# Half-size products for the attention keys and the attention value rows in the first two layers of a hybrid model

## Chip, cores and metric

One core of one Trainium2 chip runs the kernel; it is one launch. The metric is the time of an execution on the device in microseconds (us), the median of several runs. All data are 32-bit floats. The engines are TensorE (PE, matmuls, with PEld for its weight loads), VectorE (DVE), ScalarE (ACT), GpSimd (POOL) and SyncE (SP, which issues most DMA transfers).

## What is computed

Two hybrid layers (attention, retention and a gated state attention side by side), then a third block with a linear recurrence, grouped attention and a mixture of experts. Batch 1, 256 tokens, width 1024. Of a layer:

```python
h = rmsnorm(x, norm_w)
proj = jnp.matmul(h, w_in)                      # 256 x 1024 times 1024 x 3336
(aq, ak, av, ag, bq, bk, bv, bg, cq, ck, cv, co, cg, ci, cf) = jnp.split(proj, cuts, axis=-1)
ya = moba_attention(split_heads(aq, A_HEADS), split_heads(ak, A_HEADS), split_heads(av, A_HEADS))
ya = merge_heads(ya) * jax.nn.silu(ag)          # 8 heads of 64, causal softmax with a slope per head
yb = head_norm(retention(...), ret_norm_w) * jax.nn.silu(bg)
qk = jax.nn.silu(causal_dwconv(jnp.concatenate([cq, ck], axis=-1), conv_w, conv_b))
yc = mlstm(q, k, v, i_pre, f_pre)               # gates from ci, cf
yc = head_norm(yc * jax.nn.sigmoid(co), mlstm_norm_w) * jax.nn.silu(cg)
x = x + jnp.matmul(jnp.concatenate([ya, yb, yc], axis=-1), w_out)
```

The change touches only how two pieces of `proj` are made, `ak` (keys) and `av` (values).

## The kernel before

The input projection is cut into nine groups of columns, numbered 0 to 8 (`IN_GROUPS`), in this order: gates and state output, state queries and keys, attention queries (group 2), attention keys (group 3), state values and output gate (group 4), attention values (group 5), attention gate, retention queries and keys, retention values and gate. Each group's 2 MB of weights come by one DMA of SP into one of six ring slots (L531); a slot is loaded again when PE has reported the end of the group that used it (`pj_ready`).

A group is made in one of two ways. As eight products: `project_T` (L1046) or `project` (L1053) run over eight slices of 128 of the width and two halves of the output, into one bank of PSUM for each half; ACT copies each half out (`used`). Or as seven products of half the size each (`seven_products`, L1165 in the form with tokens on the partitions, `ROW_FORM`, L1169 in the other), after Strassen and Winograd: the token and width halves of the activations are combined once a layer (`sum_rows`: S1 to S4), the four blocks of a group's weights are combined in place in the ring slot by DVE (`mix`: T3, T2, T1, T4, L1945 to L1954, each 128 x 1024), and the products M1, M3, M7, M6, M5, M2 and M4 are put together by ACT copies (`keep`) and DVE additions (`fold_most`, `fold_last`, L1967 and L1979). T3 is wanted before M7, T2 before M6, T1 before M5, and T4 and the corner C22 before M4. Before the change groups 1, 4, 7 and 8 of a layer and one group of the third block are made so.

Every engine has its own list of instructions in an order written out by hand, and they meet through semaphores that only count up; `seven`, `mixed_through`, `PJ_L` and `SC_L` work out the counts. Around the change the order is:

- PE: group 1, group 2, group 3 (`group(3, "T")`), a small turn of gate rows (L1216), group 4, then group 5 with the state scores (`c_scores`, L1058 and L1059) and the first attention scores (`a_scores(0)`, L1112) put between its matmuls, the state attention's sums (L1245), group 6, and group 7 (seven products again).
- DVE: mixes and folds of group 1, the convolution (L2008, L2011), the gate rows (L2021 to L2034, rows of 4 x 256), `gated(qkC)` (L1904), a copy (L2041), mixes and folds of group 4, the row bias of the state attention (L2049, L2052), a mask (L2057), `gated(cg)` (L1904), the scores times the bias (L2064), the first softmax (`a_softmax(0)`, L2073 to L2079; `a_normalise(0)`, L2084 to L2088), the state attention's division (from L2110), and on to group 7's mixes.
- ACT: copies of groups 2 and 3, and after the last gate row (argument 4, L2034) the row spread: four DMAs (L814) that copy row 8 of `rw`, one row of 256 for each of four heads, to all 128 partitions. L2049 waits for all four. Then the copies of group 4, the exponential of the row bias (L826) and the softmax's exponentials (L769).

Of the kernel before, what the change touches and what calls it, by code (L numbers as in the profile page):

```python
# [33 lines left out]
S = 256  # L34
# [37 lines left out]
SEVEN = {1: 0, 4: 1, 7: 2, 8: 3, 0: 0}  # L72
PER_LAYER = 4
FIRST_UNIT = {1: 2, 4: 8, 7: 14, 8: 16, 0: 2}
ROW_FORM = (4, 8)
MIX_ORDER = [(1, "T3"), (1, "T2"), (1, "T1"), (1, "T4"), (4, "T3"), (4, "T2"), (4, "T1"), (4, "T4"), (7, "T3"), (8, "T3"),
             (7, "T2"), (7, "T1"), (7, "T4"), (8, "T2"), (8, "T1"), (8, "T4")]
# [122 lines left out]
def build(nc, ins, out):  # L200
    consts_at = ins["consts_at"]
    ctx = ExitStack()
    with ctx:
# [81 lines left out]
        def u4_of(g):  # L285
            return mem4[:, 4 * S:5 * S] if g > 4 else mem3[:, 0:S]
# [5 lines left out]
        products_of = {1: rawC[:, :, 3:3 + S], 7: rawB}  # L292

        def corner(g, i, j):

            if g == 4:
                return eC[:, i, 0:S].rearrange("p (h d) -> p h d", d=HD) if j else vC[:, i, :, 0:HD]
            if g == 8:
                return vgB[:, i, S * j:S * (j + 1)].rearrange("p (h d) -> p h d", d=HD)
            return products_of[g][:, 2 * j:2 * j + 2, P * i:P * (i + 1)]  # L300
# [434 lines left out]
        def _(act):  # L735
# [13 lines left out]
            for l in range(DEPTH):  # L749
# [55 lines left out]
                for c in range(2):  # L805
                    b = unit(4 + c)
                    used(A(qkA[:, 2 * c:2 * c + 2, :], b[:, :].rearrange("p (c s) -> p c s", c=2), ACT.Copy, scale=SCALE))
                    if c == 0:
                        arg(3)
                        result(A(eg[:, :, :], qkC[:, :, :], ACT.Tanh, scale=0.5))  # L810
                arg(4)
# [3 lines left out]
                for c in range(2):  # L815
                    b = unit(6 + c)
                    used(A(qkA[:, 4 + 2 * c:6 + 2 * c, :], b[:, :].rearrange("p (c s) -> p c s", c=2), ACT.Copy))
# [5 lines left out]
                for pair in range(2):  # L823
                    act.wait_ge(wC_ready, l * C_HEADS + 2 * (pair + 1))
                    w = wC[:, 2 * pair:2 * pair + 2, :]
                    result(A(w, w, ACT.Exp, scale=-1.0))  # L826
                softmax_exp(0)
                for c in range(TC):
                    b = unit(10 + c)
                    used(A(vA[:, c, :], b[:, :], ACT.Copy))  # L830
# [200 lines left out]
        def _(pe):  # L1031
# [46 lines left out]
            for l in range(DEPTH):  # L1078
# [78 lines left out]
                def seven_products(g, l):  # L1157

                    a, m, e, f = banks_of(g)
                    s1, s2, s3, s4 = late_row_sums if g > 4 else row_sums  # L1160
                    hT0, hT1 = hT[:, :, 0:P], hT[:, :, P:S]

                    def product(name, b, w, moving, first=True):
# [7 lines left out]
                        return i.then_inc(product_ready, 1) if name in PRODUCTS else i.then_inc(pj_ready, 2)  # L1171

                    arrived(g % SLOTS, l * in_loads[g % SLOTS] + g // SLOTS + 1)
                    if g < 2:
                        pe.wait_ge(sc_used, l * SC_L)
                    elif g == 4:
                        pe.wait_ge(pj_used, l * PJ_L + 6)
                    elif g == 7:
# [5 lines left out]
                    pe.wait_ge(sums_ready, 8 * l + (7 if g > 4 else 3))  # L1184
# [1595 lines left out]
```

## Time and profile before

| | us |
|---|---|
| median of three runs (lowest, highest) | 1386.65 (1385.99, 1388.26) |
| the profiled execution | 1386.36 |
| its span, first to last instruction | 1384.1 |
| PE busy | 1183.9 (86%) |
| DVE busy | 678.2 (49%) |
| ACT busy | 209.6 (15%) |

The two layers fill about the first 335 us of the span, the experts the time from about 430 us on. In all views times count from the first instruction of the span. Busy time of PE counts each matmul from its start to a modelled end; neighbours overlap by a little, so what a stretch of work costs is best read from start to start. Each matmul of 32-bit floats stands twice in the counts (56 instructions are 28 matmuls).

### The profile page before, as it was taken

The numbers are of one execution on the slowest core, as the hardware profiler recorded it, in microseconds if no ns is written. First come the engines' busy times: TensorE is split into PE (matmuls) and PEld (weight loads), VectorE is DVE, ScalarE is ACT, GpSimd is POOL, SyncE is SP. The second block draws the span as 40 slices with busy tenths as digits, with TensorE's granted clock in tenths as the row PEclk, the third lists the DMA queues.
The fourth block names the chain that finished last, engine by engine and source line by source line (L and its number), as shares of the span: only waits on it lengthen the run. The fifth ranks groups of instructions, "written<-read, shape, count | busy, mean of one in ns | idle before, by whom it ended". The sixth has DMA issues, their size and how long they took to land.

```text
span 1384.1 us, 28310 instructions
## 1 busy us (share of the span) xinstructions
PE 1183.9 (86%) x10398; PEld 629.0 (45%) x10399; DVE 678.2 (49%) x1456; ACT 209.6 (15%) x475; POOL 49.4 (4%) x84
## 2 busy tenths in 40 slices
PE   7999999999999899966787879878899986878565
PEld 7868598775764343422332324333334432333222
DVE  4668474775887445433433534433453543334323
ACT  1223021221263011011010101101110110101001
POOL 0000000001002000000000000000000000000000
PEclk9999999999999999988998999999999999999979
DMA  9943188123726999999999999999979999999997
GB/s 351 285 145 106 50 302 190 68 93 110 269 79 209 400 404 413 431 429 428 429 428 429 427 429 426 429 425 429 428 314 430 428 429 429 429 429 429 429 429 309
DMA packets 63080, 467.85 MB, mean 338 GB/s; under 512 B 6849, under 2 KB 11709, under 8 KB 38461
## 3 DMA queue, kind: packets, MB, share of 16 engines
q1 hardware_dynamic: 58556, 462.49, 81.1%
q10 hardware_dynamic: 3856, 2.65, 2.3%
q0 software_dynamic: 624, 2.10, 0.5%
q8 instruction: 31, 0.51, 0.2%
q14 instruction: 13, 0.10, 0.0%
HBM read 465.12 MB, written 1.05 MB: 337 GB/s over the span
## 4 chain that ended last, share of the span: by engine, by line
PE 59%; DMA 32%; issue 3%; DVE 3%; ACT 1%; ACTq 1%; SPq 1%; POOL 0%; POOLq 0%; DVEq 0%
DMA ring<-in_w_up_dram 30%; PE bank L1524 18%; PE bank L1046 7%; PE bank L1555 6%; PE bank L1053 5%; PE bank L1169 5%; PE bank L1165 4%; PE bank L1268 3%; DMA ring<-in_w_down_dram 2%; PE bank L1572 2%; PE bank L1505 2%; PE bank L1468 1%; PE bank L1536 1%; PE bank L1327 1%; ACTq L988 1%
## 5 line engine op out<-in xcount | busy, mean ns | idle before, releaser
L1524 PE MATMUL bank<-ring,mem 128*32 128x512 f32 x2688 | 380.4, 659 | 120.9 <-DMA ring<-in_w_up_dram 98.1
L1524 PEld LDWEIGHTS bank<-ring,mem 128*32 128x32 f32 x2688 | 104.3, 119 | 304.1 <-issue 247.3
L1555 PE MATMUL bank<-ring,mem 128*32 128x256 f32 x2560 | 155.1, 382 | 4.8 <-DMA ring<-in_w_down_dram 4.3
L1003 ACT ACTIVATE const<-bank 64x512 f32<-64x512 f32 x46 | 27.3, 594 | 795.4 <-PE bank L1524 795.4
L2649 DVE TENSOR_TENSOR mem<-bank,const 64x512 f32<-64x512 f32 x45 | 30.7, 683 | 224.5 <-PE bank L1524 224.5
L1555 PEld LDWEIGHTS bank<-ring,mem 128*32 128x32 f32 x2560 | 75.4, 109 | 73.3 <-issue 26.8
L1046 PE MATMUL bank<-ring 128*128 128x256 f32 x448 | 98.6, 380 | 0.0
L1524 PE MATMUL bank<-x_mem,mem 128*32 128x512 f32 x256 | 70.9, 704 | 30.0 <-DMA ring<-in_w_up_dram 30.0
L1046 PEld LDWEIGHTS bank<-ring 128*128 128x128 f32 x448 | 84.5, 190 | 12.2 <-issue 1.0
L2643 DVE TENSOR_TENSOR mem<-bank,const 128x256 f32<-128x256 f32 x45 | 19.3, 428 | 142.5 <-PE bank L1505 142.5
L1572 PE MATMUL bank<-mem,cg 32*128 32x256 f32 x784 | 70.0, 425 | 5.0 <-DVE mem L2696 4.9
L1053 PE MATMUL bank<-ring 128*128 128x512 f32 (+2 forms) x192 | 67.4, 505 | 1.5 <-DVE ring L1863 1.3
L2690 DVE COPY cg<-bank 128x256 f32<-128x256 f32 x48 | 20.4, 424 | 86.8 <-PE bank L1572 86.8
L1505 PE MATMUL bank<-xn,vC 128*32 128x256 f32 x784 | 54.2, 389 | 0.2 <-DVE vC L2468 0.2
L721 POOL COPY mem<-x_mem 128x256 f32 x48 | 19.2, 400 | 898.6 <-PE bank L1555 445.5
L1524 PEld LDWEIGHTS bank<-x_mem,mem 128*32 128x32 f32 x256 | 18.2, 125 | 72.1 <-issue 36.9
L2659 DVE SCALAR_TENSOR_TENSOR mem<-const 64x512 f32<-64x512 f32 x45 | 49.3, 1096 | 1.6
L1169 PE MATMUL bank<-ring 128*128 128x128 f32 x432 | 49.6, 275 | 0.0
L1169 PEld LDWEIGHTS bank<-ring 128*128 128x128 f32 x432 | 49.0, 192 | 0.8 <-issue 0.7
L1053 PEld LDWEIGHTS bank<-ring 128*128 128x128 f32 x192 | 37.2, 199 | 26.1 <-issue 20.3
L1572 PEld LDWEIGHTS bank<-mem,cg 32*128 32x128 f32 x784 | 31.1, 182 | 34.3 <-issue 32.8
L2696 DVE COPY mem<-bank 128x256 f32<-128x256 f32 x48 | 20.4, 424 | 49.3 <-PE bank L1555 49.3
(452 smaller groups left out, 1429.0 us busy)
## 6 DMA issues: line engine op xcount, KB each, us to landing
ring<-in_w_up_dram SPq DMA_DIRECT2D x64, 2048.0 KB, 28.6
ring<-in_w_gate_dram SPq DMA_DIRECT2D x54, 2048.0 KB, 32.1
ring<-in_w_down_dram SPq DMA_DIRECT2D x53, 2048.0 KB, 26.8
ring<-in_w_in_dram SPq DMA_DIRECT2D x19, 2048.0 KB, 14.0
x_mem<-in_w_gate_dram SPq DMA_DIRECT2D x10, 2048.0 KB, 31.9
x_mem<-in_w_down_dram SPq DMA_DIRECT2D x10, 2048.0 KB, 28.9
ring<-in_w_out_dram SPq DMA_DIRECT2D x6, 2048.0 KB, 14.5
ring<-in_w_in_dram SPq DMA_DIRECT2D x2, 1056.0 KB, 6.6
```

What stands on the lines that cost most here:

```text
L1003: A(u_sb, UB[2 * T:4 * T, :], ACT.Copy).then_inc(ex["uc"], 1)
L1046: i = mm(b[:, S * j:S * j + S], w[:, k, P * (c + j):P * (c + j + 1)], hT[:, k, :], start=(k == 0), stop=(k == KC - 1))
L1053: i = mm(b[:, 0:n], hT[:, k, P * c:P * (c + 1)], w[:, k, 0:n], start=(k == 0), stop=(k == KC - 1))
L1165: i = mm(b[:, 0:S], moving[:, k, :], w[:, k, :], start=(first and k == 0), stop=(k == 3), skip_group_check=True)
L1169: i = mm(b[:, P * j:P * (j + 1)], w[:, k, P * j:P * (j + 1)], moving[:, k, :], start=(first and (j, k) == (0, 0)), stop=(k == 3), skip_gro ...
L1268: mm(PJ[2 * c + h][:, :], lhs[:, P * c:P * (c + 1)], w_out[h][:, k, :], start=first, stop=False)
L1505: i = mm(pairs_of(dst[quarter[q], 0:QD]), chosen[:, c, :], contracted(xn[:, c, :], q), start=(c == 0), stop=(c == TC - 1), skip_group_chec ...
L1524: i = mm(gate_up_bank(q), xT[:, at:at + T], w[q // 2][:, c, 512 * (q % 2):512 * (q % 2 + 1)], start=(h == 0 and c == 0 and not begun), sto ...
L1555: i = mm(YB[quarter[q], 0:QD], hT_sb[:, at:at + T], w[:, c, cols_of[q]], start=(h == 0 and c == 0), stop=(h == 1 and c == 3), skip_group_c ...
L1572: i = mm(OUT[2 * c + q // 2][:, half], gT[quarter[q], P * c:P * (c + 1)], y_sb[quarter[q], :], start=False, stop=False, skip_group_check=True)
L2649: tt(g_sb, GB[0:2 * T, :], gate_bias, ALU.add).then_inc(ex["gc"], 1)
L2659: stt(out=chunked(h_sb), in0=natural(tanh_g), scalar=1.0, in1=natural(u_sb), op0=ALU.add, op1=ALU.mult).then_inc(ex["h"], 1)
```

## The change

Groups 3 and 5 of both layers become seven products: `SEVEN`, `PER_LAYER`, `FIRST_UNIT`, `ROW_FORM` and `MIX_ORDER` take them in, with group 3 in the other form and group 5 in row form, and both use the early sums of the activations. On DVE the four mixes of group 3 stand between the gate rows, its folds around `gated(qkC)`; group 5's mixes stand between group 4's folds and the row bias work, its T4 and folds ahead of the first softmax and its last fold behind it. ACT's copies of keys and values are replaced by `keep_first` and `keep_corner`. On PE the state scores stand behind M1 of group 5, and `a_scores(0)` behind M5; groups 3, 4, 5 and 6 wait for the corners of the group before that shares their banks.

```diff
--- before.py
+++ after.py
@@ -69,12 +69,13 @@
...
 
-SEVEN = {1: 0, 4: 1, 7: 2, 8: 3, 0: 0}
-PER_LAYER = 4
-FIRST_UNIT = {1: 2, 4: 8, 7: 14, 8: 16, 0: 2}
-ROW_FORM = (4, 8)
-MIX_ORDER = [(1, "T3"), (1, "T2"), (1, "T1"), (1, "T4"), (4, "T3"), (4, "T2"), (4, "T1"), (4, "T4"), (7, "T3"), (8, "T3"),
-             (7, "T2"), (7, "T1"), (7, "T4"), (8, "T2"), (8, "T1"), (8, "T4")]
+SEVEN = {1: 0, 3: 1, 4: 2, 5: 3, 7: 4, 8: 5, 0: 0}
+PER_LAYER = 6
+FIRST_UNIT = {1: 2, 3: 6, 4: 8, 5: 10, 7: 14, 8: 16, 0: 2}
+ROW_FORM = (4, 5, 8)
+MIX_ORDER = [(1, "T3"), (1, "T2"), (1, "T1"), (1, "T4"), (3, "T3"), (3, "T2"), (3, "T1"), (3, "T4"),
+             (4, "T3"), (4, "T2"), (4, "T1"), (4, "T4"), (5, "T3"), (5, "T2"), (5, "T1"), (5, "T4"),
+             (7, "T3"), (8, "T3"), (7, "T2"), (7, "T1"), (7, "T4"), (8, "T2"), (8, "T1"), (8, "T4")]
 PRODUCTS = {name: n + 1 for n, name in enumerate(("M1", "M3", "M7", "M6", "M5", "M2"))}
...
@@ -283,18 +284,20 @@
...
         def u4_of(g):
-            return mem4[:, 4 * S:5 * S] if g > 4 else mem3[:, 0:S]
+            return mem4[:, 4 * S:5 * S] if g > 5 else mem3[:, 0:S]
 
...
             return PJ[n], PJ[n + 1], *((PJ[2 - n], PJ[3 - n]) if g > 4 else (SC[0], SC[1]))
-        products_of = {1: rawC[:, :, 3:3 + S], 7: rawB}
+        products_of = {1: rawC[:, :, 3:3 + S], 3: qkA[:, 4:8, :], 7: rawB}
 
...
                 return eC[:, i, 0:S].rearrange("p (h d) -> p h d", d=HD) if j else vC[:, i, :, 0:HD]
+            if g == 5:
+                return vA[:, i, S * j:S * (j + 1)].rearrange("p (h d) -> p h d", d=HD)
             if g == 8:
...
@@ -808,13 +811,12 @@
...
                         result(A(eg[:, :, :], qkC[:, :, :], ACT.Tanh, scale=0.5))
+                keep_first(3, l)
                 arg(4)
...
                     act.dma_start(wC[:, h, 0:S], rw[h:h + 1, 8, :].unsqueeze(1).to_broadcast([1, P, S])).then_inc(row_spread, 16)
-                for c in range(2):
-                    b = unit(6 + c)
-                    used(A(qkA[:, 4 + 2 * c:6 + 2 * c, :], b[:, :].rearrange("p (c s) -> p c s", c=2), ACT.Copy))
+                keep_corner(3, l)
                 keep_first(4, l)
...
@@ -824,10 +826,11 @@
...
                     result(A(w, w, ACT.Exp, scale=-1.0))
+                keep_first(5, l)
+                keep_corner(5, l)
+                act.wait_ge(kept, seven(KEPT, l, 5, "C11"))
+                act.sem_inc(pj_used, 2)
                 softmax_exp(0)
-                for c in range(TC):
-                    b = unit(10 + c)
-                    used(A(vA[:, c, :], b[:, :], ACT.Copy))
                 softmax_exp(1)
...
@@ -1154,10 +1157,10 @@
...
 
-                def seven_products(g, l):
+                def seven_products(g, l, behind={}):
 
                     a, m, e, f = banks_of(g)
-                    s1, s2, s3, s4 = late_row_sums if g > 4 else row_sums
+                    s1, s2, s3, s4 = late_row_sums if g > 5 else row_sums
                     hT0, hT1 = hT[:, :, 0:P], hT[:, :, P:S]
...
@@ -1168,22 +1171,32 @@
...
                                        start=(first and (j, k) == (0, 0)), stop=(k == 3), skip_group_check=True)
-                        return i.then_inc(product_ready, 1) if name in PRODUCTS else i.then_inc(pj_ready, 2)
+                        i.then_inc(product_ready, 1) if name in PRODUCTS else i.then_inc(pj_ready, 2)
+                        if name in behind:
+                            behind[name]()
 
...
                         pe.wait_ge(sc_used, l * SC_L)
+                    elif g == 3:
+                        pe.wait_ge(kept, seven(KEPT, l, 1, "C11"))
+                        pe.wait_ge(folded, seven(FOLDED, l, 1, "C21"))
                     elif g == 4:
+                        pe.wait_ge(kept, seven(KEPT, l, 3, "C11"))
+                        pe.wait_ge(folded, seven(FOLDED, l, 3, "C21"))
                         pe.wait_ge(pj_used, l * PJ_L + 6)
+                    elif g == 5:
+                        pe.wait_ge(kept, seven(KEPT, l, 4, "C11"))
+                        pe.wait_ge(pj_used, l * PJ_L + 10)
                     elif g == 7:
...
                     product("M1", a, weights_of(g, 0, 0), hT0[:, 0:4, :])
-                    pe.wait_ge(sums_ready, 8 * l + (7 if g > 4 else 3))
+                    pe.wait_ge(sums_ready, 8 * l + (7 if g > 5 else 3))
                     product("M3", m, weights_of(g, 1, 1), s4)
-                    pe.wait_ge(sums_ready, 8 * l + (8 if g > 4 else 4))
+                    pe.wait_ge(sums_ready, 8 * l + (8 if g > 5 else 4))
                     pe.wait_ge(mixed, mixed_through(l, g, "T3"))
...
@@ -1205,9 +1218,7 @@
...
                 group(2, "T")
-                pe.wait_ge(kept, seven(KEPT, l, 1, "C11"))
-                pe.wait_ge(folded, seven(FOLDED, l, 1, "C21"))
-                group(3, "T")
+                seven_products(3, l)
                 pe.wait_ge(act_res, l * RES_L + 4)
...
@@ -1223,18 +1234,16 @@
...
 
-                slot, n = 5 % SLOTS, IN_GROUPS[5][1]
-                arrived(slot, l * in_loads[slot] + 1)
-                b, w = pj(10), slot_cols(slot, n)
-                project(b, w, 0, n, range(2))
-                pe.wait_ge(folded, seven(FOLDED, l, 4, "C21"))
-                pe.wait_ge(tr_used, l * TR_L + 7)
-                c_scores(range(C_HEADS))
-                project(b, w, 0, n, range(2, KC)).then_inc(pj_ready, 1)
-                pe.wait_ge(pj_used, l * PJ_L + 8)
-                a_scores(0)
-                group(5, "tok", (1,))
-                pe.wait_ge(pj_used, l * PJ_L + 10)
+                def state_scores():
+                    pe.wait_ge(folded, seven(FOLDED, l, 4, "C21"))
+                    pe.wait_ge(tr_used, l * TR_L + 7)
+                    c_scores(range(C_HEADS))
+
+                def first_scores():
+                    pe.wait_ge(pj_used, l * PJ_L + 8)
+                    a_scores(0)
+
+                seven_products(5, l, {"M1": state_scores, "M5": first_scores})
                 pe.wait_ge(sc_used, l * SC_L + 4)
...
@@ -1245,6 +1254,8 @@
...
                     i.then_inc(sc_ready, 1)
+                pe.wait_ge(kept, seven(KEPT, l, 5, "C11"))
+                pe.wait_ge(folded, seven(FOLDED, l, 5, "C21"))
                 group(6, "T", (0,))
...
@@ -1988,6 +1999,7 @@
...
                 fold_last(1, l)
+                mix(3, l, "T3")
                 v.wait_ge(params_in, 16 * N_PARAM_LOADS)
...
@@ -2025,16 +2037,21 @@
...
                 st.do(v.reciprocal(rw[:, 6, :], rw[:, 6, :]))
+                mix(3, l, "T2")
                 st.do(tt(rw[:, 5, :], rw[:, 5, :], rw[:, 6, :], ALU.mult))
...
                 st.do(v.tensor_tensor_scan(rw[:, 6, :], rw[:, 7, :], rw[:, 5, :], 0.0, ALU.mult, ALU.add))
+                mix(3, l, "T1")
                 st.do(tt(rw[:, 7, :], rw[:, 0, :], rw[:, 6, :], ALU.subtract))
...
                 arg(tt(rw[:, 2, :], rw[:, 6, :], rw[:, 8, :], ALU.add))
+                mix(3, l, "T4")
+                fold_most(3, l)
 
...
                 gated(qkC[:, :, :], eg[:, :, :], qkC[:, :, :]).then_inc(qkC_ready, 1)
+                fold_last(3, l)
 
...
@@ -2043,6 +2060,7 @@
...
                 fold_most(4, l)
+                mix(5, l, "T3")
                 fold_last(4, l)
...
@@ -2050,6 +2068,7 @@
...
                     ts(wC[:, h, 0:S], wC[:, h, 0:S], acol[:, h:h + 1], 0.0, ALU.subtract, ALU.max).then_inc(wC_ready, 1)
+                mix(5, l, "T2")
                 result(7)
...
@@ -2058,6 +2077,7 @@
...
                 st.go(gated(cg[:, :, 0:256], eC[:, :, 256:512], cg[:, :, 0:256]))
+                mix(5, l, "T1")
                 for h in range(C_HEADS):
...
@@ -2101,7 +2121,10 @@
...
 
+                mix(5, l, "T4")
+                fold_most(5, l)
                 a_softmax(0)
+                fold_last(5, l)
                 a_normalise(0)
...
```

## Rows read from the trace of the kernel before

**Rows 1.** Windows, both layers: stretch, us; busy PE, PEld, DVE, ACT, POOL; clock, DMA.

```profile
59.98:172.80 112.82, 112.82 (x564) 79.43 (x563) 73.55 (x150) 23.57 (x64) 4.62 (x3) 1.00 0.36 103
223.32:336.00 112.68, 112.68 (x563) 79.32 (x561) 74.38 (x154) 24.30 (x66) 6.19 (x4) 1.00 0.30 87
```

**Rows 2.** Timeline of PE, layer 0: start us, us, engine, line, tiles, count.

```profile
18.98 12.67 PE L1169 MATMUL bank<-ring 128*128 128x128 f32 x112
...
31.93 27.79 PE L1046 MATMUL bank<-ring 128*128 128x256 f32 x128
...
59.98 12.35 PE L1165 MATMUL bank<-ring 128*128 128x256 f32 x56
72.17 1.88 PE L1053 MATMUL bank<-ring 128*128 128x512 f32 x4
73.98 0.71 PE L1058 MATMUL bank<-x_mem 64*128 64x256 f32 x4
...
75.59 5.42 PE L1053 MATMUL bank<-ring 128*128 128x512 f32 x12
...
81.80 7.13 PE L1053 MATMUL bank<-ring 128*128 128x512 f32 x16
88.77 2.79 PE L1245 MATMUL bank<-vC,x_mem 128*128 128x65 f32 x24
```

**Rows 3.** Timeline of DVE, layer 0: mix and last fold, group 1.

```profile
21.04 1.23 DVE L1948 TENSOR_TENSOR ring<-ring 128x1024 f32<-128x1024 f32 x1 [1.53 <-PE bank L1169]
...
31.76 0.42 DVE L1967 TENSOR_TENSOR mem<-bank,mem 128x256 f32<-128x256 f32 x1 [2.36 <-PE bank L1169]
```

**Rows 4.** Timeline of DVE: steps of the gate chain, layers 0 and 1.

```profile
46.31 1.68 DVE L2027 RECIPROCAL x_mem<-x_mem 4x256 f32<-4x256 f32 x1
...
50.79 0.41 DVE L2034 TENSOR_TENSOR x_mem<-x_mem 4x256 f32<-4x256 f32 x1
...
210.76 0.41 DVE L2034 TENSOR_TENSOR x_mem<-x_mem 4x256 f32<-4x256 f32 x1
```

**Rows 5.** View of line L814, the row spread, layers 0 and 1.

```profile
L814 ACTq DMA_DIRECT2D x_mem<-x_mem x4: 596/618/1547, 51.2 to 53.2; - x4
...
DMA to landing us min/median/max: 7.2/13.7/20.0
...
L814 ACTq DMA_DIRECT2D x_mem<-x_mem x4: 477/668/1621, 211.2 to 213.1; - x4
...
DMA to landing us min/median/max: 8.0/14.3/19.0
```

**Rows 6.** Timeline of DVE from L2049 on, layer 0; L2049 of layer 1.

```profile
73.15 0.87 DVE L2049 TENSOR_SCALAR x_mem<-x_mem,small 128x128 f32<-128x128 f32 x4 [0.28 <-DMA x_mem<-x_mem]
...
78.19 1.94 DVE L2064 SCALAR_TENSOR_TENSOR x_mem<-bank,x_mem 128x384 f32<-128x384 f32 x4
81.90 0.55 DVE L2073 SCALAR_TENSOR_TENSOR x_mem<-const,bank 128x384 f32<-128x384 f32 x1 [1.77 <-PE bank L1112]
...
87.21 0.35 DVE L2088 TENSOR_SCALAR x_mem<-x_mem,small 128x256 f32<-128x256 f32 x1
91.66 0.23 DVE L2110 COPY small<-bank 128x4 f32<-128x4 f32 x2 [4.11 <-PE bank L1245]
...
236.12 0.86 DVE L2049 TENSOR_SCALAR x_mem<-x_mem,small 128x128 f32<-128x128 f32 x4
```

**Rows 7.** Timelines of DVE and PE, layer 0: T1 and M2 of group 7.

```profile
113.72 1.22 DVE L1951 TENSOR_TENSOR ring<-ring 128x1024 f32<-128x1024 f32 x1
...
116.95 3.74 PE L1169 MATMUL bank<-ring 128*128 128x128 f32 x32
```

**Rows 8.** Timeline of PE, then windows, at the third block's start.

```profile
337.56 1.09 PE L1075 MATMUL bank<-const,xn 128*128 128x128 f32 x8 [1.27 <-DVE xn L2219]
339.48 4.42 PE L1053 MATMUL bank<-ring 128*128 128x256 f32 x12 [0.83 <-DVE ring L1863]
...
340.00:342.00 2.00, 2.00 (x6) 1.57 (x5) 1.39 (x3) 0.00 (x0) 0.70 (x1) 0.50 1.07 402
```


## Prediction

> **What bounds the kernel now.** I read four views in this order. The table of windows over most of either layer shows TensorE (PE) busy for all of 112.82 and 112.68 us, at full clock, with the DMA engines at about a third [rows 1]. So here a microsecond of PE is a microsecond of the layer, as long as nobody makes PE wait. The same row of work in layer 1 stands 163.34 us after that of layer 0 (223.32 against 59.98 [rows 1]); I use that offset to carry PE times from one layer to the other. PE's timeline [rows 2] gives the prices. VectorE (DVE) is busy 73.55 of the 112.82 us, but not evenly, so its timeline has to be read at every place where PE will now ask it for something [rows 3, 4, 6, 7]. Last I read the row spread, the four transfers that ScalarE (ACT) issues at L814 and DVE needs at L2049 [rows 5]: in layer 0 DVE sits idle for its landing (0.28 us, released by a DMA), in layer 1 it landed some 4 us early (213.1 + 19.0 = 232.1, used at 236.12) [rows 5, 6].
>
> **PE's saving.** Groups 2 and 3 (keys) take 27.79 us, 13.9 each; seven products in the same form, group 1, take 12.67 [rows 2]: 1.2 us saved on group 3. Half of group 5 runs from 81.80 to 88.77, 6.97 us, so the group costs 13.94; seven products in row form, group 4, go from 59.98 to 72.17, 12.19 [rows 2]: 1.75 saved. That is 3.0 us a layer, 6.0 in all, if every new wait is covered.
>
> **New work on DVE and ACT.** Each group brings DVE four mixes of 1.23 us and five folds of 0.42 [rows 3], 7 us a group. ACT loses four copies and gets six smaller ones; it is busy for 23.57 us of 112.82 [rows 1], so this is covered. Renumbered counts and other banks cost nothing by themselves. On SP, the load into a ring slot still waits for the end of the group that used it; those loads (output weights) are needed 50 us later.
>
> **Group 3, where the mixes fall into the gate chain.** The state attention's gate rows are a chain of small DVE steps, L2021 to L2034, whose end lets ACT issue the row spread. The change puts T2 after L2027 and T1 after L2031, so both stand ahead of L2034. T4, the folds and the last fold stand behind it, in time in which DVE is idle today for PE.
> Layer 0: group 3's first product starts at 31.93 + 13.9 = 45.8. In group 1 the first mix that needs a product starts 2.06 us after the group's start (21.04 against 18.98 [rows 2, 3]), so T2 may start at 47.9; L2027 ends at 47.99 [rows 4]. No wait: the chain grows by two mixes, 2.5 us, and L2034 ends at 53.7 instead of 51.2. PE needs T2 at 51.2 and T1 at 53.0 (three and four products of 1.79 in); they are ready at 49.3 and 52.1. T4 and three folds are ready at 56.3, and the last product starts at 56.6: just covered.
> Layer 1: the chain ran 159.97 us after that of layer 0 (210.76 against 50.79 [rows 4]), 3.4 us earlier by PE's clock. So L2027 ends at about 207.95, while T2 must wait for a product until 47.9 + 163.3 = 211.2. The rest of the chain is queued behind it, and L2034 ends at 211.17 + 5.6 = 216.8.
> Group 4 now shares banks with group 3 and waits for its last fold, which in group 1 ended 13.2 us after the start (32.18 against 18.98 [rows 2, 3]): 59.0. That uncovers 0.4 us, so group 4 starts at 59.05 instead of 59.98.
>
> **The row spread decides group 5.** From the first issue to the last landing it takes 53.2 + 20.0 - 51.2 = 21.9 us in layer 0 and 213.1 + 19.0 - 211.2 = 20.9 in layer 1 [rows 5]. Issued 2.5 and 5.6 us later, it lands at 75.6 and 237.75. Without it DVE would be ready for L2049 when group 4's last fold is done, 0.93 earlier than today: 72 and 235.2. So L2049 is 2.5 and 1.6 us later than now, and call its start S. Behind L2049 hang the rest of the mixes and folds of group 5 and the first softmax:
> today L2064 ends at 80.13, S + 6.98 [rows 6]. T2 goes mostly into the gap in which DVE waits for ACT (+0.1), T1 into full time (+1.25): S + 8.35. T4 and four folds take 2.85: S + 11.2. From the softmax's start to the end of its scaling, today 81.90 to 87.56 [rows 6], 5.66: S + 16.8. The last fold fits in the wait for ACT. Then comes L2110, which today waits 4.11 us for PE [rows 6], and from there DVE is dense.
> PE meanwhile: group 5 starts at 59.05 + 12.19 = 71.25; with c_scores (73.98 to 75.59 [rows 2]) and three products it is at its fourth at 78.05. That needs T2 (78.9) and ACT's copy of the second product, behind its exponentials (79.45): 1.4 us of waiting. The fifth needs T1, S + 6.45 = 82.05: 0.9. The first scores need L2064: 0.2. L1245 then starts at S + 12.85 = 88.5 against 88.77: the 3 us are gone, 0.3 is left. In layer 1: 250.6 against 252.1, 1.5 left.
>
> **Then DVE is late for group 7.** L2110 starts at 92.4 instead of 91.66 in layer 0 (+0.75) and 254.55 instead of 255.0 in layer 1 (-0.45). From it to the end of group 7's T1, 113.72 + 1.22 = 114.94 [rows 7], DVE is one row after the other, with a single pause for a POOL step that moves along. PE starts M5, the product that needs it, one product before M2: 116.95 - 1.79 = 115.16 [rows 7], only 0.2 us later. So T1 sets PE there: +0.6 us against today in layer 0, -0.6 in layer 1. Behind that DVE waits for PE again, PE has no gaps in which to lose or win time, and the rest moves as a block.
>
> **Sum.** +0.6 - 0.6 = 0.0 on the profiled run's 1386.36 us (span 1384.1 and 2.3 around it); the median of the three runs is 0.3 higher, so 1386.7.
>
> **What the trace doesn't show.** The spread in its new neighbourhood: bounds are the fastest and the slowest parts of today's two. The first head landed after 7.2 or 8.0 us, the other three in 14.7 (4.9 each) or 12.9 (4.3 each) [rows 5], so 20.1 to 22.7 us from the first issue; I take each layer's own sum. Below: -1.8 and -0.8 us for the two layers, above +0.8 and +1.8. After a wait PE may restart slower than at once; as DVE sets the end of group 7, up to 1 us a layer of that is covered, and I take 0.
>
> All four heads read partitions 0 to 3. The Trainium skill, SBUF — State Buffer, section "Door 1: The DMA port swizzle", says that these partitions share one port of 27.2 GB/s. By that, 128 KB a head would take 4.8 us whatever runs beside it; 4.9 agrees, 4.3 is quicker than the page allows and stands as measured. By the page the spread would take about 21.3 us in both layers (an estimate, with its 2 us of fixed cost), and the sum would be -0.3 instead of 0.0.
>
> **Rivals.**
> *The spread is quicker in layer 1*, because it is issued 7 us after the weight load of L531 that ran beside it and that load is nearly done. Then it could land by 235.2 and layer 1 would keep its 2.9 us: 1383.8. For it: three heads took 12.9 there, not 14.7. Against: it needs 2.55 us less than today, more than the lower bound gives. Chance 0.12.
> *PE stays the bound in both layers*, the spread and the mixes covered: -2.95 a layer, 1380.8. Against: a DMA row stands ahead of L2049 already today, and two mixes are put ahead of its issue. Chance 0.06.
> *The spread is longer, and the kernel slower.* Place: L2049 in both layers. Price: each microsecond past 75.6 or 237.75 goes through L2064, the softmax and L2110 to group 7's T1, one for one. It decides from 1.4 us a layer; the upper bound gives 2.6, 1389.3, and any slow restart comes on top. For it: a second weight load and the first output weights run beside it in layer 0. Against: the same queue is full beside it today. Chance 0.12.
> *The clock falls after group 5's waits.* In the third block idle times of 1.27 and 0.83 us at 336 to 339.5 are followed by a stretch at 0.50, 1.2 GHz [rows 8]; layer 0 gets 1.4 and 0.9 within 4 us. At half clock for some 3 us PE loses 1.7, of which DVE's lateness covers about 0.5: 1387.9. Chance 0.10.
>
> **How the numbers follow.** Forecast 1386.7 with 0.60, the rivals as given. A measurement of this kernel can tell about 0.2%, 2.8 us, from no change: bounds 1383.9 and 1389.4. Faster: PE's rival and most of layer 1's, with a little of the forecast's own spread, 0.14. Slower: most of the longer spread and a little of the others, 0.12. The range leaves out the far rivals: 1383.9 to 1389.2.
>
> **What would show it.** In the changed profile: group 3 as 112 instructions in about 12.7 us; L2034's counterpart 2.5 and 5.6 us later; DVE's row at L2049 idle 3 to 4 us (layer 0) and about 2 (layer 1) for the DMA; PE waiting inside group 5 for ACT's copy and DVE's T1, and before group 7's fifth product for DVE by about 1 us; L2110 no longer waiting for PE. It is wrong if L2049 waits for a fold instead of the DMA, or if PE has no wait before that fifth product.

## The result, and the profile after

The changed kernel takes 1389.63 us (median; 1384.81 to 1392.39) against 1386.04 (1384.09 to 1389.55) for the kernel before, measured beside it: ratio 1.0025, 95% interval 1.0017 to 1.0032. It is slower, by 3.6 us (1389.63 - 1386.04). The profiled execution took 1390.14 us, with a span of 1388.0.

First the page's line of busy times, then a table of windows: layer 0 from the start of group 1 to the same point of layer 1, and layer 1 from there to the first product of the third block. Columns: stretch, us; busy PE, PEld, DVE, ACT, POOL; clock, DMA.

```profile
PE 1182.0 (85%) x10542; PEld 640.5 (46%) x10543; DVE 704.7 (51%) x1492; ACT 209.7 (15%) x479; POOL 49.5 (4%) x84
...
20.54:183.56 163.02, 160.79 (x929) 129.45 (x928) 116.02 (x225) 33.50 (x84) 5.18 (x4) 1.00 0.57 179
183.56:342.48 158.92, 154.09 (x882) 123.82 (x881) 111.25 (x219) 34.36 (x86) 6.49 (x4) 0.98 0.42 122
```

Before, the same two stretches took 163.34 us (the offset of [rows 1]) and 155.24 (182.32 = 18.98 + 163.34, to 337.56 [rows 2, 8]). So layer 0 won 0.3 us and layer 1 lost 3.7; the sum, 3.4, is close to the 3.6 between the medians. (The two profiled executions differ by 3.9 us in span: the changed one also reached group 1 1.6 us later, and took 1.0 us less behind the two layers.) In layer 1 the clock is not 1.00 throughout. PE's busy time fell by 1.9 us (from 1183.9), not by the 6.0 that the smaller products save.

PE's timeline says where. The rows of layer 0 answer to those of [rows 2] and [rows 7]; the rows that begin with 210.32 are layer 1. The 64 instructions at 60.76 and 226.88 are group 4 (56) and M1 of group 5.

```profile
47.30 12.67 PE L1172 MATMUL bank<-ring 128*128 128x128 f32 x112
59.90 0.41 PE L1227 MATMUL bank<-const,x_mem 4*128 4x4 f32 x4
60.76 14.05 PE L1168 MATMUL bank<-ring 128*128 128x256 f32 x64 [0.45 <-DVE mem L1978]
...
82.73 1.99 PE L1168 MATMUL bank<-ring 128*128 128x256 f32 x8 [0.64 <-DVE ring L1962]
...
116.30 2.05 PE L1172 MATMUL bank<-x_mem,ring 128*128 128x128 f32 x16 [0.52 <-DVE ring L1962]
...
210.32 12.67 PE L1172 MATMUL bank<-ring 128*128 128x128 f32 x112
222.92 0.41 PE L1227 MATMUL bank<-const,x_mem 4*128 4x4 f32 x4
226.88 17.09 PE L1168 MATMUL bank<-ring 128*128 128x256 f32 x64 [3.56 <-ACTq L800]
...
278.07 7.31 PE L1172 MATMUL bank<-x_mem,ring 128*128 128x128 f32 x64
```

In layer 1 PE stands still for 3.56 us ahead of group 4, and the same 64 instructions then take 17.09 us instead of 14.05: 6.6 us in two lines. The release is named "ACTq", ScalarE's own list: PE waits for ACT's copy of group 3's corner (`keep_corner(3, l)`). ACT's timeline shows what stood ahead of that copy. A row "ACTq ... x4" is the issue of the four transfers of the row spread, from the start of the first to the end of the fourth; first layer 0, then layer 1.

```profile
55.10 4.89 ACTq L818 DMA_DIRECT2D x_mem<-x_mem  x4
60.03 0.38 ACT L790 ACTIVATE mem<-bank 128x256 f32<-128x256 f32 x1 [4.53 <-issue]
...
218.11 8.24 ACTq L818 DMA_DIRECT2D x_mem<-x_mem  x4
226.40 0.39 ACT L790 ACTIVATE mem<-bank 128x256 f32<-128x256 f32 x1 [7.88 <-issue]
```

Before, the four issues took about 3.5 us in either layer:

```profile
51.25 3.47 ACTq L814 DMA_DIRECT2D x_mem<-x_mem  x4
...
211.21 3.53 ACTq L814 DMA_DIRECT2D x_mem<-x_mem  x4
```

Now they take 4.89 and 8.24. In layer 1 the corner copy, which is behind them on ACT, starts at 226.40, 3.4 us after PE finished the group (210.32 + 12.67 = 222.99). In layer 0 the issues ended at 59.99, just as PE finished the group (47.30 + 12.67 = 59.97), and the copy was over at 60.41 (60.03 + 0.38), ahead of DVE's last fold, for which group 4 waits 0.45 us. The windows of TensorE's clock around it:

```profile
222.00:226.20 4.20, 1.32 (x13) 1.11 (x12) 1.78 (x4) 0.00 (x0) 0.00 (x0) 1.00 0.84 27
226.20:229.60 3.40, 2.71 (x7) 2.21 (x8) 0.00 (x0) 0.39 (x1) 0.00 (x0) 0.50 0.83 27
229.60:233.00 3.40, 3.40 (x10) 2.68 (x9) 1.23 (x1) 0.38 (x1) 0.00 (x0) 0.50 0.83 31
233.00:240.00 7.00, 7.00 (x34) 6.17 (x33) 3.94 (x6) 0.39 (x1) 0.00 (x0) 1.00 1.00 284
```

PE was busy for 1.32 of 4.20 us, and for the 6.8 us after that the granted clock is 0.50, 1.2 GHz. That is the other 3.04 us (17.09 - 14.05).

DVE's rows at the places that the prediction named, which answer to those of [rows 4] and [rows 6]:

```profile
54.65 0.41 DVE L2048 TENSOR_TENSOR x_mem<-x_mem 4x256 f32<-4x256 f32 x1
...
76.37 0.87 DVE L2067 TENSOR_SCALAR x_mem<-x_mem,small 128x128 f32<-128x128 f32 x4 [2.73 <-DMA x_mem<-x_mem]
...
92.99 0.22 DVE L2133 COPY small<-bank 128x4 f32<-128x4 f32 x2
...
217.66 0.41 DVE L2048 TENSOR_TENSOR x_mem<-x_mem 4x256 f32<-4x256 f32 x1
...
242.72 0.86 DVE L2067 TENSOR_SCALAR x_mem<-x_mem,small 128x128 f32<-128x128 f32 x4
...
259.92 0.23 DVE L2133 COPY small<-bank 128x4 f32<-128x4 f32 x2 [0.34 <-PE bank L1254]
```

Layer 0 is of the kind forecast: L2067 (L2049 before) waits for the spread, 2.73 us where 3 to 4 were expected, and L2133 (L2110 before) no longer waits for PE. In layer 1 it is the other way round: L2067 comes at 242.72, behind folds of a late group 4 and without a wait for a DMA, and L2133 waits for PE again.

### The profile page after: what moved, and what is told of

It is laid out like the page before. It is cut to its first block, busy times and chain, and to the rows that moved or that the text cites. A ratio compares the mean times of both kernels' runs of the same rounds, so it can differ in the third digit from the quotient of the medians.

```text
span 1388.0 us, 28678 instructions
## 1 busy us (share of the span) xinstructions
PE 1182.0 (85%) x10542; PEld 640.5 (46%) x10543; DVE 704.7 (51%) x1492; ACT 209.7 (15%) x479; POOL 49.5 (4%) x84
## 4 chain that ended last, share of the span: by engine, by line
PE 50%; DMA 32%; DVE 5%; issue 3%; ACTq 1%; ACT 1%; SPq 1%; POOL 0%; POOLq 0%; DVEq 0%
DMA ring<-in_w_up_dram 30%; PE bank L1535 18%; PE bank L1566 6%; PE bank L1168 4%; PE bank L1172 3%; PE bank L1279 3%; PE bank L1049 3%; DMA ring<-in_w_down_dram 2%; PE bank L1583 2%; PE bank L1056 2%; PE bank L1516 2%; PE bank L1479 1%; PE bank L1547 1%; PE bank L1338 1%; ACTq L991 1%
## 5 line engine op out<-in xcount | busy, mean ns | idle before, releaser
L1172 PE MATMUL bank<-ring 128*128 128x128 f32 x656 | 74.9, 275 | 0.0
L1172 PEld LDWEIGHTS bank<-ring 128*128 128x128 f32 x656 | 74.3, 192 | 0.9 <-issue 0.7
L1049 PE MATMUL bank<-ring 128*128 128x256 f32 x320 | 71.0, 380 | 0.0
L1168 PE MATMUL bank<-ring 128*128 128x256 f32 x272 | 64.7, 396 | 4.7 <-ACTq L800 3.6
L1049 PEld LDWEIGHTS bank<-ring 128*128 128x128 f32 x320 | 60.2, 190 | 8.9 <-issue 1.0
L1168 PEld LDWEIGHTS bank<-ring 128*128 128x128 f32 x272 | 53.0, 198 | 14.6 <-issue 5.5
## 6 DMA issues: line engine op xcount, KB each, us to landing
ring<-in_w_in_dram SPq DMA_DIRECT2D x19, 2048.0 KB, 12.8
```

The source lines that it names most:

```text
L1049: i = mm(b[:, S * j:S * j + S], w[:, k, P * (c + j):P * (c + j + 1)], hT[:, k, :], start=(k == 0), stop=(k == KC - 1))
L1168: i = mm(b[:, 0:S], moving[:, k, :], w[:, k, :], start=(first and k == 0), stop=(k == 3), skip_group_check=True)
L1172: i = mm(b[:, P * j:P * (j + 1)], w[:, k, P * j:P * (j + 1)], moving[:, k, :], start=(first and (j, k) == (0, 0)), stop=(k == 3), skip_gro ...
```

## The experiments

**Theory:** the loss is ACT's queue in layer 1. ACT's issue of the spread became long, the corner copy stands behind it, PE waits for the copy and then runs at half clock. **First rival:** the spread and the mixes make DVE so late that group 7 waits for it, and PE's wait in group 4 is hidden behind that anyway. **Second rival:** the loss sits in one of the two halves of the change by itself (group 3's mixes in the gate chain, or group 5's smaller products), whatever ACT does. Kernels that ran beside each other share the runs of the kernel before, whose median was 1386.8 or 1385.99.

**Three ways to take the wait away.** `nowait`: PE's group 4 no longer waits for group 3's corner copy. Only group 5 writes that bank again, and it stays behind the copy, so the data do not need this wait at all.

```diff
                     elif g == 4:
-                        pe.wait_ge(kept, seven(KEPT, l, 3, "C11"))
                         pe.wait_ge(folded, seven(FOLDED, l, 3, "C21"))
```

> The changed kernel with one wait of PE left out: group 4 no longer waits for ACT's corner copy of group 3 (that copy reads a bank which PE writes again only in group 5, and group 5 waits for a later step of ACT). Issue theory: in layer 1 ACT spends 8.2 us in issuing the row spread, its corner copy stands behind that, PE waits 3.6 us and runs at half clock for 6.8 us after it. Then here group 4 of layer 1 starts within 0.5 us, the clock stays at 1.00 until the third block, and the kernel is 3.5 to 4.5 us faster than the changed one: about 0 against the kernel before (-1 to +1). Lateness theory (the spread's landing and DVE's mixes alone make the loss): no gain, +3 to +4 against the kernel before, and the wait is seen at the next place.

Measured: 1386.36 us, ratio to before 0.9995 [0.9986, 1.0004]. PE's timeline of this kernel, layer 0 and then group 4 of layer 1, and last ACT's issue in layer 1:

```profile
79.03 1.99 PE L1168 MATMUL bank<-ring 128*128 128x256 f32 x8 [0.39 <-ACT ring L790]
81.67 1.99 PE L1168 MATMUL bank<-ring 128*128 128x256 f32 x8 [0.64 <-DVE ring L1961]
...
115.23 2.05 PE L1172 MATMUL bank<-x_mem,ring 128*128 128x128 f32 x16 [0.52 <-DVE ring L1961]
...
222.55 14.05 PE L1168 MATMUL bank<-ring 128*128 128x256 f32 x64 [0.30 <-issue]
...
217.04 8.24 ACTq L818 DMA_DIRECT2D x_mem<-x_mem  x4
```

ACT's issue is as long as before the edit, 8.24 us, but the copy isn't waited for, group 4 is back at 14.05 us, and the loss is gone. What is left is the kernel that the prediction described: PE waits for ACT and DVE in group 5 and for DVE before group 7's fifth product. That the loss goes with PE's wait alone speaks against both rivals.

`pool`: GpSimd issues the spread instead of ACT. Every wait stays.

```diff
+                pool.wait_ge(act_arg, l * ARG_L + 4)
+                for h in range(C_HEADS):
+                    pool.dma_start(wC[:, h, 0:S], rw[h:h + 1, 8, :].unsqueeze(1).to_broadcast([1, P, S])).then_inc(row_spread, 16)
...
-                for h in range(C_HEADS):
-                    act.dma_start(wC[:, h, 0:S], rw[h:h + 1, 8, :].unsqueeze(1).to_broadcast([1, P, S])).then_inc(row_spread, 16)
```

> The changed kernel with the row spread issued by GpSimd instead of ACT; every wait of PE stays, also group 4's for the corner copy. Issue theory: ACT's queue is free, the corner copy of layer 1 ends 0.4 us after its product, group 4 waits at most 0.5 us (for the last fold) and the clock stays up: 3 to 4.5 us faster than the changed kernel, about 0 against the kernel before, if the transfers land as early as from ACT. If group 4's wait came from the corner copy's own place or from the fold, it stays and nothing is won.

Measured: 1386.19 us, 0.9999 [0.9991, 1.0008]. The view of the issuing line in layer 1 (min, median and max of one issue in ns, then the first and the last start) and PE's group 4:

```profile
L695 POOL DMA_DIRECT2D x_mem<-x_mem x4: 546/546/604, 218.4 to 220.1; - x4
...
223.85 8.44 PE L1169 MATMUL bank<-ring 128*128 128x256 f32 x38 [0.45 <-DVE mem L1979]
```

From GpSimd four issues take 2.2 us, and PE waits only 0.45 us, for DVE's last fold. The corner copy with its wait is harmless when nothing long stands ahead of it on ACT. The Trainium skill, "DMA: Bandwidth & Descriptors", section "Issuing engines are not separate DMA queues", says that issuing from several engines only saves the issuing sequencer's time, which is usually small against the transfer. Here that time was 8.24 us of 21.3 (218.11 to the last landing at 239.41), and it was the part that cost.

`beside`: neither ACT nor PE is touched. In layer 1 SP holds the weight load of group 8 back until DVE has mixed T1 of group 3, so that it runs beside the spread instead of ahead of it.

```diff
                     slot_free(turn, l)
+                    if (l, turn) == (1, 8):
+                        sp.wait_ge(mixed, mixed_through(l, 3, "T1"))
```

> The changed kernel with one load moved: in layer 1 the weight load of group 8, which there ends before or as the spread begins, is held back until T1 of group 3, 1.6 us before the spread's issue, so that it runs beside the spread as in the kernel before. The wait of PE for the corner copy stays in the program. If ACT's issue is long (8.2 us) because the spread's own packets already run while it issues, it falls to 3.5 to 5 us here, the wait in group 4 falls below 0.5 us and 3.5 to 4.5 us are won. If the length of the issue has nothing to do with the load beside it, it stays at about 8 us and so does the wait.

Measured: 1386.76 us, 1.0003 [0.9993, 1.0013]. The DMA view of 205 to 230 us in 40 slices of 0.625 us, GB/s moved, the changed kernel's first, then that of `beside`; then ACT's issue and PE's group 4 in `beside`:

```profile
GB/s 0 0 0 0 0 0 0 0 0 0 69 98 292 410 390 400 413 413 406 364 125 0 10 41 26 28 28 28 26 26 26 26 26 26 26 26 26 28 30 26
```

```profile
GB/s 0 0 0 0 0 0 0 0 0 0 0 0 0 0 0 26 0 0 0 118 167 380 416 393 413 398 400 226 103 82 100 90 82 79 82 90 84 62 43 41
...
217.49 2.59 ACTq L820 DMA_DIRECT2D x_mem<-x_mem  x4
...
223.15 14.05 PE L1170 MATMUL bank<-ring 128*128 128x256 f32 x64 [0.46 <-DVE mem L1980]
```

In the changed kernel the 2 MB load is over when the spread starts at 218.11, and the spread runs alone at 26 to 28 GB/s. In `beside` the load runs at about 400 GB/s right over the spread's start. The four issues then take 2.59 us, not 8.24, and PE's wait for ACT is gone. So moving the load alone shortened ACT's issue. By which mechanism isn't settled: see the last section.

**Taking the mixes out of the gate chain.** `behind`: T2 and T1 of group 3 stand behind L2048 with T4, so the spread's issue no longer waits for them.

```diff
-                mix(3, l, "T2")
                 st.do(tt(rw[:, 5, :], rw[:, 5, :], rw[:, 6, :], ALU.mult))
...
-                mix(3, l, "T1")
                 st.do(tt(rw[:, 7, :], rw[:, 0, :], rw[:, 6, :], ALU.subtract))
...
-                mix(3, l, "T4")
+                mix_rest(3, l)
                 fold_most(3, l)
```

> The changed kernel with T2 and T1 of group 3 moved behind the gate rows, so that the row spread is issued as early as in the kernel before (layer 0) or 5 us earlier than in the changed one (layer 1, where ACT's copy of the second product now sets it). Both theories expect the wait in group 4 of layer 1 to go, as ACT has ended its issuing when the corner copy is due. Issue theory: the spread's late landing then also goes, and only PE's wait of about 1.3 us for T2 in group 3 of layer 0 is new: 4 to 5 us faster than the kernel before. If PE's saving were not real or DVE's 14 us of new work a layer set the time by themselves, it would be no faster than the kernel before.

Measured: 1381.31 us, 0.9957 [0.9944, 0.9971], faster than both kernels. ACT's and PE's rows:

```profile
53.03 7.38 PE L1172 MATMUL bank<-ring 128*128 128x128 f32 x64 [1.71 <-DVE ring L1959]
...
222.48 14.05 PE L1168 MATMUL bank<-ring 128*128 128x256 f32 x64 [0.63 <-ACTq L800]
...
213.13 8.82 ACTq L818 DMA_DIRECT2D x_mem<-x_mem  x3
```

The issue is long here too (8.82 us for the last three), but it begins at 212.62, 30.5 us after the start of group 1 in this layer instead of 34.6 in the changed kernel, and so ends about when PE finishes group 3: PE waits 0.63 us and stays at full clock. In layer 0 the moved T2 is late for group 3 itself (1.71 us). There is no wait left in group 5 or 7.

`behind_nowait` is both edits together.

> Both edits together: T2 and T1 of group 3 behind the gate rows, and group 4 not waiting for ACT's corner copy of group 3. With the mixes moved, the wait in group 4 of layer 1 was 0.63 us and nothing else waited in layer 1, so by the issue theory only about 0.3 us is left to win: 5 to 6 us faster than the kernel before, within 1 us of the kernel with the mixes moved alone.

Measured: 1380.86 us, 0.9967 [0.9954, 0.9980]; by its ratio it can't be told from `behind`. Its profile names no wait of PE above 0.3 us from group 3 to group 7 in either layer, and the layers take 161.07 and 152.62 us: 2.3 and 2.6 less than before, which is close to PE's saving of 3.0. In layer 0 this execution was favoured: PE started group 1 at 20.24 us here and at 19.04 in `behind`, while DVE's gate chain ended at about the same time (its last step starts at 50.93 and 51.34), so the late T2 cost group 3 some 0.35 us (13.02 - 12.67) and not 1.71. The 2.0 us by which the two kernels differ in layer 0 are therefore not shown to be the second edit's.

**The two halves alone.** `g5` leaves group 3 as before, `g3` leaves group 5 as before. Core of the edits against the changed kernel, `g5` first:

```diff
-SEVEN = {1: 0, 3: 1, 4: 2, 5: 3, 7: 4, 8: 5, 0: 0}
...
+SEVEN = {1: 0, 4: 1, 5: 2, 7: 3, 8: 4, 0: 0}
...
-                seven_products(3, l)
...
+                group(3, "T")
```

```diff
-SEVEN = {1: 0, 3: 1, 4: 2, 5: 3, 7: 4, 8: 5, 0: 0}
...
+SEVEN = {1: 0, 3: 1, 4: 2, 7: 3, 8: 4, 0: 0}
...
-                seven_products(5, l, {"M1": state_scores, "M5": first_scores})
...
+                project(b, w, 0, n, range(2))
...
+                c_scores(range(C_HEADS))
+                project(b, w, 0, n, range(2, KC)).then_inc(pj_ready, 1)
...
+                a_scores(0)
+                group(5, "tok", (1,))
```

> Group 5's half of the change alone (group 3 as eight products, as before). The gate rows and the spread are then as before, so by both theories no wait in group 4; by the working of the prediction L2110's counterpart comes 1.7 us (layer 0) and 2.1 us (layer 1) earlier: 3 to 4 us faster than the kernel before. If group 5's mixes and folds alone make DVE late: 0 or slower.

> Group 3's half of the change alone (group 5 as eight products, as before). Issue theory: the 3.6 us wait and the half clock in layer 1 stay; the spread still lands 2.5 us later, so the scores wait at L2064's counterpart in layer 0 by about 2 us: 4 to 7 us slower than the kernel before. Lateness theory: without group 5's DVE work about 1 to 2 us slower in layer 0, nothing in layer 1.

Measured: `g5` 1384.76 us, 0.9979 [0.9969, 0.9989]; `g3` 1392.45 us, 1.0041 [1.0027, 1.0054]. The sum of the two, 0.9979 + 1.0041 - 1 = 1.0020, is close to the whole change's 1.0025. That is in part luck, for the layers do not add up: in layer 0 the halves give -1.65 and +3.00 us and the whole -0.3; in layer 1 they give -1.65 and +4.76 and the whole +3.7. Group 5's half is a gain: in `g5` PE has no wait in either layer, and each layer is 1.65 us shorter (161.69 and 153.59). Group 3's half is the loss. PE's waits in `g3` and the clock behind the first of them:

```profile
82.61 0.93 PE L1114 MATMUL bank<-mem 64*128 64x128 f32 x8 [2.05 <-DVE x_mem L2077]
...
229.00 14.80 PE L1167 MATMUL bank<-ring 128*128 128x256 f32 x56 [3.56 <-ACTq L800]
...
83.83:87.25 3.42, 3.42 (x5) 1.35 (x4) 2.11 (x7) 1.17 (x5) 0.00 (x0) 0.50 0.53 194
```

Layer 1 shows the same 3.56 us for ACT. In layer 0 `g3` pays as well: DVE, late from the gate chain, holds up the scores by 2.05 us, again with half clock behind it. So the second rival is right that it is group 3's half, and wrong that ACT doesn't matter: in layer 1 the path from the mixes in the gate chain to PE leads over ACT's queue.

**What a late landing costs.** `five` is `nowait` with a fifth transfer of the same size, to a scratch tile, ahead of the four.

```diff
+                act.dma_start(tmp.rearrange("p g d -> p (g d)")[:, 0:S], rw[0:1, 8, :].unsqueeze(1).to_broadcast([1, P, S])).then_inc(row_spread, 16)
                 for h in range(C_HEADS):
...
-                v.wait_ge(row_spread, 16 * C_HEADS * (l + 1))
+                v.wait_ge(row_spread, 16 * (C_HEADS + 1) * (l + 1))
```

> The changed kernel without group 4's wait for the corner copy, and with a fifth row transfer issued ahead of the four of the row spread (head 0's row once more, to a scratch area; its data are not used). The last head then lands some 4.9 us later in both layers. If each microsecond of landing goes through the first softmax to group 7's T1 one for one, as the prediction had it: 9 to 10 us slower than without the fifth transfer (plus up to 3 us if the clock falls in the longer waits). If PE or DVE have cover there: clearly less, down to 0.

Measured: 1396.37 us, 1.0078 [1.0066, 1.0091]: 10.4 us above the kernel before that ran beside it (1385.99), where `nowait` was 0.4 below its own (1386.8). DVE's first row on the spread and PE's group 4, layer 0 and layer 1, and behind them DVE's rows of `nowait` to compare:

```profile
81.07 0.87 DVE L2067 TENSOR_SCALAR x_mem<-x_mem,small 128x128 f32<-128x128 f32 x4 [1.90 <-DMA x_mem<-x_mem]
...
249.39 0.88 DVE L2067 TENSOR_SCALAR x_mem<-x_mem,small 128x128 f32<-128x128 f32 x4 [2.79 <-DMA x_mem<-x_mem]
...
68.86 11.47 PE L1169 MATMUL bank<-ring 128*128 128x256 f32 x40 [3.75 <-ACT xn L790]
...
237.17 10.59 PE L1169 MATMUL bank<-ring 128*128 128x256 f32 x40 [3.42 <-ACT xn L790]
```

```profile
75.30 0.87 DVE L2066 TENSOR_SCALAR x_mem<-x_mem,small 128x128 f32<-128x128 f32 x4 [3.09 <-DMA x_mem<-x_mem]
...
238.42 0.87 DVE L2066 TENSOR_SCALAR x_mem<-x_mem,small 128x128 f32<-128x128 f32 x4 [2.98 <-DMA x_mem<-x_mem]
```

In `nowait` the row of DVE starts at 75.30 and 238.42, after starts of group 1 at 19.27 and 182.49; here those are 19.64 and 188.28. Counted from group 1 DVE is 5.4 and 5.2 us later, and the layers are 5.4 and 5.2 us longer (168.64 and 160.19 against 163.22 and 155.00). So past the landing in `nowait` a microsecond costs a microsecond, as the prediction priced it. ACT's issue of the four takes 12.8 and 12.6 us in this kernel, and PE waits for ACT's copies inside group 4 with half clock around it, as in the changed kernel; here that adds nothing, because DVE is later still.

The layers side by side, us from group 1 to group 1 (layer 0) and from there to the first product of the third block (layer 1), from PE's timelines of the profiled executions:

| kernel | layer 0 | layer 1 | PE's largest wait, group 4 to group 7, layer 1 |
|---|---|---|---|
| before | 163.34 | 155.24 | none |
| changed | 163.02 | 158.92 | 3.56, ACT |
| `nowait` | 163.22 | 155.00 | 0.64, DVE |
| `pool` | 163.38 | 154.84 | 0.64, DVE |
| `beside` | 163.18 | 154.60 | 0.63, DVE |
| `behind` | 163.04 | 152.96 | 0.63, ACT |
| `behind_nowait` | 161.07 | 152.62 | 0.30 |
| `g5` | 161.69 | 153.59 | none |
| `g3` | 166.34 | 160.00 | 3.56, ACT |
| `five` | 168.64 | 160.19 | 3.42, ACT |

The first rival falls with the table: in `nowait`, `pool` and `beside` DVE is late at group 7 (PE waits about 0.5 us for it there), and the layers still take what they took before. That lateness eats PE's saving, and it costs no more than that.

## Why the prediction was wrong

No change was forecast (1386.7, at most 1389.2); the kernel became 3.6 us slower, to 1389.6.

**The step that failed** is one sentence on ACT: four copies less, six smaller ones more, "it is busy for 23.57 us of 112.82 [rows 1], so this is covered". Busy time says nothing about an engine's queue. In `keep_corner(3, l)` the change puts a copy for which PE waits directly behind four DMA issues that ACT makes one after the other; before, the copies of keys stood there, which PE wanted for group 5 at the earliest, a whole group (12 us) later. I named what is queued behind the mixes on DVE, and didn't do it for ACT, although the four issues had their row [rows 5]. Of group 4 the prediction says only that it waits for group 3's last fold; the wait for the corner copy, which the change puts ahead of the same group, has no term in the sum. With their 3.5 us as a price, ACT would have been free by 216.8 + 3.5 = 220.3, before the end of group 3: no wait. So the row of before alone would have passed the step; what it hid was that 3.5 us was not the price in the new place. The issue moved to where the weight load ahead of it had just ended, and took 8.24 us. The prediction noticed that neighbourhood ("issued 7 us after the weight load") and used it only for the landing.

**What the term measured.** Layer 1: PE's wait 3.56, half clock 3.04, PE's saving 3.0: 3.56 + 3.04 - 3.0 = +3.6; measured +3.7 (158.92 - 155.24). The forecast for layer 1 was -0.6. There both of the prediction's signs of being wrong came true: L2067 stands behind a fold, without a wait for the DMA (242.72), and PE has no wait before group 7's fifth product (the 64 instructions at 278.07 are the second to the fifth).

**The rest of the sum held.** `nowait`, in which only this wait is missing, changed the layers by -0.1 and -0.2 us (forecast +0.6 and -0.6) and the median by -0.4 (1386.36 - 1386.8; 0.9995, [0.9986, 1.0004]); the forecast was 0.0. Point by point:

- PE's saving, 3.0 a layer: group 3 takes 12.67 us (forecast 12.7), `g5` is 1.65 a layer (1.75), `behind_nowait` 2.3 and 2.6.
- The gate chain: L2048 starts at 54.65 and 217.66 and so ends 0.4 us later; forecast for its end 53.7 and 216.8. The profiled execution started group 1 1.56 and 1.24 us later than the one before, so relative to PE it is within 0.3 us. In `nowait`, which started group 1 at 19.27, it ends at 53.78 in layer 0.
- The spread, forecast 21.9 and 20.9 us within 20.1 to 22.7: 55.10 to 76.35 and 218.11 to 239.41, so 21.25 and 21.3; the prediction's other figure, 21.3 in both layers, was met. The rival of a longer spread was not what made the kernel slower, and the one of a quicker spread in layer 1 didn't come true either.
- The waits inside group 5 were in the right places and too large: 1.4 for ACT and 0.9 for DVE were forecast, `nowait` has 0.39 and 0.64, and none for the scores. Before group 7's fifth product about 1 us was forecast; it is 0.52.
- L2110 (now L2133): it no longer waits for PE in layer 0, as forecast. In layer 1 it waits 0.34 us, because PE had lost more than DVE.

**The clock rival** had the mechanism and not the place. It expected half clock in layer 0 after group 5's waits of 1.4 and 0.9 us and priced it at 1.7 us. Those waits turned out smaller, and the granted clock stayed at full there. It fell in layer 1 after the one wait of 3.56 us that the prediction didn't have, for 6.8 us, and cost 3.04. The range's upper end, 1389.2, lies just under the 1389.3 of the longer spread; the fall of the clock was priced at 1387.9.

Most of PE's saving of 6 us can be had: in the profiled execution of `behind_nowait` the layers keep 4.9 of it (2.3 + 2.6) with the same smaller products, with the late start of layer 0 in its favour. Of `behind`'s 5.0 us between profiled executions (1379.1 against 1384.1 of span) 2.5 lie ahead of the third block (335.04 against 337.56); the other 2.5 lie behind it, in work that no edit touches. What stands there varied between 1044.1 and 1048.5 us among the profiled executions of all these kernels, so how much of the median's 5.5 us is the edit's own stays open.

## What to carry to other kernels

When a change puts something that another engine waits for onto an engine's list, read what stands directly ahead of it there, DMA issues included: an engine with 80% idle time can still be blocked for 8 us by issuing four transfers. A price read from the trace holds for the place in which it was read; if the change moves the step past a neighbour (here a weight load), bound it anew. And a wait of PE costs more than its length when the granted clock falls behind it: here 3.56 us became 6.6.

## What the runs showed of the hardware

The time that ACT needs to issue the same four transfers of 128 KB ranged from 2.59 to 9.3 us. The view of the issuing line in layer 1 of the changed kernel (min, median, max of one issue in ns; then the time from issue to landing in us):

```profile
L818 ACTq DMA_DIRECT2D x_mem<-x_mem x4: 482/1428/4812, 218.1 to 221.5; - x4
...
DMA to landing us min/median/max: 6.9/12.6/17.9
```

The fourth issue alone took 4.81 us and ended at 226.35, 1.3 us after the first transfer had landed (218.11 + 6.9 = 225.0). The same holds in the four other kernels in which the four issues took over 8 us (`nowait`, `g3`, `behind`, `behind_nowait`, all in layer 1): the fourth ended 1.3 to 1.4 us after the first landing. In `five` the fifth issue ended 1.3 us (layer 0) and 1.4 us (layer 1) after the second landing, and in layer 1 the fourth 1.3 us after the first.

What stood beside the issue, from the DMA views: where a weight load ran on until 4.3 us or more after the first issue, the four took between 2.59 us (layer 1 of `beside`) and 4.9 (layer 0 of the changed kernel), and 3.5 in both layers before the change. Where the load was over at the first issue, they took 8.24 (the changed kernel, `nowait` and `g3`). In `behind` it ended 3.6 us after the first issue, while the fourth was being issued, and they took 9.3. In `five` the four that follow the extra one took 12.8 us with a load beside their first 4.1 us (layer 0) and 12.6 without one (layer 1). So the load's place goes with the length, and the long issues end as a landing comes in; why, no run here shows. From GpSimd the same four took 2.2 us in either layer.

What the spread itself took varied much less: 21.25 and 21.3 us in the changed kernel, and from the first issue to the last landing between 20.9 and about 23 in all kernels with these four transfers; where it ran alone it moved 26 to 28 GB/s.
